# State-space recurrence in chunks of four tokens instead of token by token

**Profiler page.** How to read it: one execution, slowest core, us unless ns; L and a number is a source line. 1 busy time by engine, 2 the same in 40 slices (tenths; PEclk the granted TensorE clock), 3 DMA queues, 4 the chain that set the end, 5 groups by cost and what they waited for, 6 DMA issues and landing times.

```text
span 1633.6 us, 21456 instructions
## 1 busy us (share of the span) xinstructions
PE 1499.7 (92%) x7404; PEld 1200.4 (73%) x7404; DVE 1360.8 (83%) x1464; ACT 934.7 (57%) x1058; POOL 318.7 (20%) x225
## 2 busy tenths in 40 slices
PE   3797979999978796999999999999999999999696
PEld 0676568986766556888888888887887887888485
DVE  7998657644459857999999999999999999999997
ACT  2111243333410114887887887887878878878485
POOL 5377069202037501000000000000000000002600
PEclk9998989999989897999999999999999999999999
DMA  9463458796922024999999999999999999999891
GB/s 358 142 224 128 138 189 288 256 314 230 330 82 78 26 78 157 387 395 344 387 401 346 387 397 347 387 396 348 387 390 353 388 390 348 389 387 355 312 374 76
DMA packets 221173, 477.25 MB, mean 292 GB/s; under 512 B 7840, under 2 KB 40768, under 8 KB 221120
## 3 DMA queue, kind: packets, MB, share of 16 engines
q1 hardware_dynamic: 216336, 460.39, 77.8%
q0 software_dynamic: 4496, 15.75, 2.4%
q10 hardware_dynamic: 288, 0.42, 0.1%
HBM read 469.70 MB, written 6.83 MB: 292 GB/s over the span
## 4 chain that ended last, share of the span: by engine, by line
PE 76%; DVE 16%; issue 3%; ACT 2%; POOL 1%; DMA 1%; DVEq 0%; ACTq 0%; POOLq 0%
PE ps L1558 12%; PE ps L1560 12%; PE ps L1559 12%; PE ps L1573 6%; PE ps L1575 5%; PE ps L1574 5%; PE ps L1383 3%; DVE xn L966 2%; PE ps L1450 2%; PE ps L1454 2%; PE ps L1452 2%; DVE w_lo L1196 2%; PE ps L1253 2%; PE ps L1309 2%; PE ps L1586 1%
## 5 line engine op out<-in xcount | busy, mean ns | idle before, releaser
L1196 DVE TENSOR_TENSOR w_lo<-ring,w_hi 128x1024 fp32r<-128x1024 f32 x672 | 825.0, 1250 | 57.1 <-ACT w_hi L776 24.6
L776 ACT CAST w_hi<-ring 128x1024 fp32r<-128x1024 f32 x672 | 706.3, 1054 | 201.2 <-PE ps L1560 126.4
L1558 PE MATMUL ps<-w_hi,hg_hi 128*128 128x512 f32 x896 | 354.0, 395 | 15.0 <-DVE w_lo L1196 12.9
L1560 PE MATMUL ps<-w_lo,hg_hi 128*128 128x512 f32 x896 | 349.4, 390 | 0.0
L1559 PE MATMUL ps<-w_hi,hg_lo 128*128 128x512 f32 x896 | 349.0, 389 | 0.0
L1558 PEld LDWEIGHTS ps<-w_hi,hg_hi 128*128 128x128 f32 x896 | 168.2, 188 | 53.3 <-DVE w_lo L1196 17.6
L1560 PEld LDWEIGHTS ps<-w_lo,hg_hi 128*128 128x128 f32 x896 | 168.1, 188 | 35.8
L1559 PEld LDWEIGHTS ps<-w_hi,hg_lo 128*128 128x128 f32 x896 | 168.4, 188 | 33.6
L1573 PE MATMUL ps<-w_hi,eT_hi 128*128 128x512 f32 x448 | 178.6, 399 | 5.3 <-DVE w_lo L1196 5.2
L1575 PE MATMUL ps<-w_lo,eT_hi 128*128 128x512 f32 x448 | 174.8, 390 | 0.0
L1574 PE MATMUL ps<-w_hi,eT_lo 128*128 128x512 f32 x448 | 174.5, 390 | 0.0
(11 more groups left out here) (280 smaller groups left out, 1928.9 us busy)
## 6 DMA issues: line engine op xcount, KB each, us to landing
ring<-moe_gate_dram SPq DMA_DIRECT2D x112, 1024.0 KB, 9.4
ring<-moe_up_dram SPq DMA_DIRECT2D x112, 1024.0 KB, 9.2
ring<-moe_down_dram SPq DMA_DIRECT2D x112, 1024.0 KB, 6.5
ring<-w_ada_dram SPq DMA_DIRECT2D x48, 1024.0 KB, 8.0
ring<-w_gate_dram SPq DMA_DIRECT2D x11, 1024.0 KB, 8.1
ring<-w_up_dram SPq DMA_DIRECT2D x11, 1024.0 KB, 5.5
ring<-w_down_dram SPq DMA_DIRECT2D x11, 1024.0 KB, 9.7
ring<-w_in_dram SPq DMA_DIRECT2D x10, 1024.0 KB, 10.0
```

The source lines that it names most:

```text
L776: nc.scalar.copy(w_hi[(U0 + u) % SPLITS][:], ring[:, n % SLOTS, UNIT * (u % 2):UNIT * (u % 2) + UNIT]).then_inc(e_high, 1)
L1196: TTo(w_lo[(U0 + u) % SPLITS][:], ring[:, n % SLOTS, UNIT * (u % 2):UNIT * (u % 2) + UNIT], w_hi[(U0 + u) % SPLITS][:].bitcast(F32), ALU.s ...
L1558: M(bank, hg_hi[:, kk, :], hi[:, part], start=(kk == 0), stop=False)
L1560: ins = M(bank, hg_hi[:, kk, :], lo[:, part], start=False, stop=(kk == KC - 1))
```

**Old kernel.**

| | us |
|---|---|
| median of 3 runs | 1636.08 (1635.79 to 1639.28) |
| profiled execution, its time / its span | 1635.42 / 1633.6 |
| layer 0: last piece of the first hT on the chain starts | 59.87 |
| layer 0: hT on TensorE, mixer | 60 to 214 |
| layer 0: dense feed-forward, end of its last matmul | 454.7 |
| layer 1: mixer | 468 to 615 |
| layer 1: experts | from 637 to the end |

**Reference program.**

```python
mod = silu(c) @ w_ada[l] + b_ada[l]
h = modulate(rms_norm(x, norm_mix_g[l]), sh_m, sc_m)
proj = h @ w_in[l]                    # u 512 | q 512 | k 128 | v 128
# s5_mixer: 32 groups of 16 channels, 64 complex states each
lam_bar = exp(lam * step)
b_bar = ((lam_bar - 1.0) / lam)[..., None] * b
bu = einsum('gph,blgh->blgp', b_bar, u)
state[t] = lam_bar * state[t-1] + bu[t]      # associative_scan over 256 tokens
y = einsum('ghp,blgp->blgh', c, states).real + d_skip * u
y = gelu(y);  y = y * sigmoid(y @ w_glu)
# attention with sinks, RMS norms, w_out
x = x + g_m * (concat(y_ssm, y_attn) @ w_out[l])
x = x + g_f * f(modulate(rms_norm(x, norm_ffn_g[l]), sh_f, sc_f))
```

**Patch.** Four consecutive tokens become one chunk, and the scan runs over 64 chunks. u is projected with the tokens of a chunk in four groups of 32 partitions (`project_u`: 32-column weights taken from hT with a stride of four tokens), and VectorE's block transpose turns it into U: four tokens times 32 channels in the partitions, 64 chunks in the free dimension. Three kinds of matrices are built from powers of lam_bar: W1 (b times powers, transposed by TensorE) feeds the state of a chunk's end; CW (c times powers) reads the state of the chunk before out to each of the four tokens; TP (products of c, powers and b, with d_skip on its diagonal) holds what the tokens of a chunk give each other. There are two halves of eight state tiles instead of eight rounds of two, and the turning back is done by VectorE. The tables have 64 columns instead of 256. In layer 0 the powers of b and c are made by VectorE; in layer 1 they are made by GpSimd during layer 0's feed-forward part, in whose down projection TensorE makes TP and after which it makes W1. The skip is part of TP, so gelu reads PSUM. Units are q, k and v only; in layer 1 they alternate between two banks. The host pads b to 32 columns. The order of the streamed w_ada and w_in chunks in layer 0 is changed slightly.

```diff
-GT = P // GROUP
+LCH = 4
+NSC = T // LCH
...
+        W1 = place("W1", [P, PAIRS, 2, P], offset=r_split)
...
+        TP = place("TP", [P, PAIRS, LCH, 32], offset=r_tab + 24576)
+        CW = place("CW", [P, LCH + 1, 2, PAIRS, 32], offset=r_blk)
...
-        UNITS = [("u", 0), ("u", 1), ("u", 2), ("u", 3), ("q", 0), ("q", 1), ("q", 2), ("q", 3),
-                 ("v", 0), ("k", 0), ("v", 1), ("v", 2)]
+        UNITS = [("q", 0), ("q", 1), ("q", 2), ("q", 3), ("k", 0), ("v", 0), ("v", 1), ("v", 2)]
...
         def double(ops, l, m, part, link, tmp):
             n = 1 << m
-            wide = lambda v: v[:, m, l, :].unsqueeze(2).to_broadcast([P, PAIRS, n])
+            wide = lambda v: v[:, m + 2, l, :].unsqueeze(2).to_broadcast([P, PAIRS, n])
...
+        def power_step(ops, link, dst, src, tmp, scale, turn):
+            _, _, q, n = dst.shape
+            over = lambda v: v.unsqueeze(2).to_broadcast([P, q, n])
+            ops.tensor_tensor(dst, src, scale.unsqueeze(3).to_broadcast([P, 2, q, n]), ALU.mult)
+            ops.tensor_tensor(tmp[:, 0], src[:, 1], over(turn[0]), ALU.mult)
+            link(ops.tensor_tensor(tmp[:, 1], src[:, 0], over(turn[1]), ALU.mult))
+            return ops.tensor_tensor(dst, dst, tmp, ALU.add)
...
+        def b_chain(ops, link, l):
+            by_h = lambda v: v[:].rearrange("p m (q h) -> p m q h", h=32)
+            src = by_h(b_raw[l])
+            ops.tensor_copy(b_pow[:, :, :, LCH - 1, :], src)
+            for i in range(LCH - 2, -1, -1):
+                dst = b_pow[:, :, :, i, :]
+                ins = power_step(ops, link, dst, src, by_h(b_tmp[l]), lam(l), (lis[:, l, 1, :], lis[:, l, 2, :]))
+                if i:
+                    link(ins)
+                src = dst
+            ins.then_inc(b_made, 1)
+        def c_chain(ops, eng, link, l, powers):
+            for k in powers:
+                if k:
+                    turn, scale = (lis[:, l, 0, :], lis[:, l, 1, :]), lam(l)
+                else:
+                    turn, scale = (sv["nki"][:, l, :], sv["nki"][:, l, :]), kap[:, l]
+                by_h = lambda v: v[:].rearrange("p m (q h) -> p m q h", h=GROUP)
+                power_step(ops, link, by_h(c_pow[l][k + 1]), by_h(c_pow[l][k]), by_h(chain_t), scale,
+                           turn).then_inc(x_made, 1)
+                eng.wait_ge(x_made, 6 * l + k + 1)
...
+            def spread_c(l, k):
+                pool.wait_ge(x_made, 6 * l + k + 1)
                 if l:
-                    pool.wait_ge(e_free, SPLITS + 4 * GG)
-                pool.dma_start(bcs[:], bc[l]).then_inc(bc_in, 16)
+                    pool.wait_ge(a_split, 2 * k + 2)
+                v = c_pow[l][k + 1][:].rearrange("p m (q h) -> p m q h", h=GROUP)
+                link(nc.gpsimd.memset(CW[:, k], 0.0))
+                link(nc.gpsimd.tensor_copy(CW[0:64, k, :, :, 0:GROUP], v[0:64]))
+                nc.gpsimd.tensor_copy(CW[64:P, k, :, :, GROUP:32], v[64:P]).then_inc(cw_ready, 1)
+                pool.wait_ge(cw_ready, (LCH + 1) * l + k + 1)
...
-                nc.gpsimd.tensor_tensor(re, zr, cs, ALU.mult)
-                link(nc.gpsimd.tensor_tensor(im, zi, sn, ALU.mult))
-                link(nc.gpsimd.tensor_tensor(re, re, im, ALU.subtract))
-                ins = nc.gpsimd.tensor_tensor(im, zr, sn, ALU.mult)
-                if l == 0:
-                    ins = nc.gpsimd.tensor_tensor(st_t[j % 2][:], zi, cs, ALU.mult)
-                link(ins)
-                nc.gpsimd.tensor_tensor(im, im, st_t[j % 2][:], ALU.add).then_inc(rotated, 1)
             nc.gpsimd.memset(zeros[:], 0.0).then_inc(zeros_set, 1)
             pool.wait_ge(params_in, 16)
...
+            pool.wait_ge(tp_psum, 2)
+            pool.wait_ge(bc_in, 64)
+            b_chain(nc.gpsimd, link, 1)
+            c_chain(nc.gpsimd, pool, link, 1, range(LCH + 1))
+            spread_skip(nc.gpsimd, 1)
+            pool.wait_ge(x_made, 12)
+            pool.wait_ge(tp_psum, 2)
+            first_columns(nc.gpsimd, 1, link, range(6), tab_t[1]).then_inc(table1, 1)
+            for k in range(LCH + 1):
+                spread_c(1, k)
+                if k == 2:
+                    clear_products(1)
+            pool.wait_ge(e_free, U0 + SPLITS)
+            spread_decay(1)
             nc.gpsimd.memset(kz[:], 0.0).then_inc(kz_zero, 1)
-            for j in range(8):
-                turn_back(1, j)
...
+            def w1_copy(n):
+                act.wait_ge(w1_psum, n + 1)
+                src = ps[:, 2:6, :].rearrange("p b n -> p (b n)")
+                dst = W1[:, 8 * (n % 2):8 * (n % 2) + 8].rearrange("p q m s -> p (q m s)")
+                for part in (slice(0, 1024), slice(1024, 2048)):
+                    ins = nc.scalar.copy(dst[:, part], src[:, part])
+                ins.then_inc(w1_out, 1)
+            def tp_copy(l, r, bank):
+                act.wait_ge(tp_psum, 2 * l + r + 1)
+                act.wait_ge(tp_zero, l + 1)
+                src = ps[:, bank:bank + 2, :].rearrange("p b (q d n) -> p (b q) d n", d=LCH, n=32)
+                for i in range(LCH):
+                    rows = slice(32 * i, 32 * i + 32)
+                    ins = nc.scalar.copy(TP[rows, 8 * r:8 * r + 8, i:LCH, :], src[rows, :, 0:LCH - i, :])
+                ins.then_inc(tp_out, 1)
...
             state_scalars()
-            link(first_columns(V, 0, link, range(5), tab_t[0]))
+            dve.wait_ge(bc_in, 32)
+            b_chain(V, link, 0)
             norm(0)
-            link(first_columns(V, 0, link, range(5, 6), tab_t[0]))
+            link(first_columns(V, 0, link, range(4), tab_t[0]))
             for l in range(DEPTH):
                 if l == 0:
                     dve.wait_ge(const_in, 16)
                     take(0, 0)
-                    first_columns(V, 0, link, range(6, 7), tab_t[0]).then_inc(table0, 1)
                     for cg in range(1, 4):
                         take(0, cg)
                     finish_mod(0, 0)
                 modulate(2 * l)
+                def turn_u(j):
+                    dve.wait_ge(u_psum, 2 * l + j + 1)
+                    for t in range(TT):
+                        ins = V.transpose(U[:, 8 * j:8 * j + 8, 32 * t:32 * t + 32], ps[:, 6 + j, T * t:T * t + T])
+                    ins.then_inc(u_turned, 1)
                 if l == 0:
-                    dve.wait_ge(table0, 1)
-                    double(V, 0, 7, "cos", link, tab_t[0]).then_inc(table0_cos, 1)
-                    dve.wait_ge(table0_cos, 1)
-                    dve.wait_ge(table0_sin, 1)
-                if l:
+                    link(first_columns(V, 0, link, range(4, 6), tab_t[0]))
+                    c_chain(V, dve, link, 0, range(2))
+                    turn_u(0)
+                    c_chain(V, dve, link, 0, range(2, LCH + 1))
+                    spread_skip(V, 0)
+                    turn_u(1)
+                else:
+                    turn_u(0)
+                    turn_u(1)
                     dve.wait_ge(table1, 1)
-                def skip(u):
-                    dve.wait_ge(y_psum, 8 * l + 2 * u + 2)
-                    d0 = PRM["d_skip"][0] + u
-                    STT(yT[:, u, :], uT[:, u, :], prms[:, l, d0:d0 + 1], ps[:, Y_BANK[u % 2], 0:T],
-                        ALU.mult, ALU.add).then_inc(y_skip, 1)
-                for j in range(8):
-                    b = 2 + 2 * (j % 2)
-                    re, im = (ps[:, b + m, :].rearrange("p (q n) -> p q n", q=2) for m in (0, 1))
-                    cs, sn = cos_t[:, 2 * j:2 * j + 2, :], sin_t[:, 2 * j:2 * j + 2, :]
-                    zr, zi = z_re[j % 2], z_im[j % 2]
-                    dve.wait_ge(bu_psum, 8 * l + j + 1)
-                    if 8 * l + j >= 2:
-                        dve.wait_ge(rotated, 8 * l + j - 1)
+                flat = lambda v, h: v[:, 8 * h:8 * h + 8, :].rearrange("p q n -> p (q n)")
+                def scan_half(h):
+                    re, im = ps[:, 2 + h, :], ps[:, 4 + h, :]
+                    cs, sn, zr, zi, sr, si = (flat(v, h) for v in (cos_t, sin_t, z_re, z_im, s_re, s_im))
+                    dve.wait_ge(bu_psum, 2 * l + h + 1)
+                    if 2 * l + h:
+                        dve.wait_ge(rotated, 2 * l + h)
                     TTo(zr, re, cs, ALU.mult)
                     link(TTo(rot_a[:], im, sn, ALU.mult))
-                    link(TTo(zr, zr, rot_a[:], ALU.add))
+                    TTo(zr, zr, rot_a[:], ALU.add)
                     TTo(zi, im, cs, ALU.mult)
                     TTo(rot_b[:], re, sn, ALU.mult).then_inc(bu_used, 1)
-                    dve.wait_ge(bu_used, 8 * l + j + 1)
+                    dve.wait_ge(bu_used, 2 * l + h + 1)
                     link(TTo(zi, zi, rot_b[:], ALU.subtract))
-                    for q in range(2):
-                        decay = sv["dec"][:, l, 2 * j + q:2 * j + q + 1].to_broadcast([P, T])
-                        for v in (zr, zi):
```

(234 more changed lines are left out.)

215 lines of the change are left out of this document (111 added, 104 removed).

**Estimate beforehand.** The prediction took TensorE to replace VectorE as the mixers' bound. Layer 1 -22 us, layer 0 -8, feed-forward stage +19 and W1 +1 summed to -10, giving 1626 us, range 1606 to 1642.

**Outcome.** The edit saved 3.2% of the run time.

The changed kernel takes 1583.12 us (median, 1582.48 to 1587.89) against 1635.93 us: 52.8 us less, ratio 0.9684 with a 95% interval of 0.9667 to 0.9700. The profiled execution has a span of 1580.6 us, 53.0 less than the 1633.6 before.

A forecast was written before the change was run, and what follows sets the result against it.

The forecast's parts named there:

- VectorE binds before, two halves of about 11 us remain, TensorE becomes the bound.: Layer 1's mixer: VectorE's eight rounds fill nearly all of 96 us; two of about 11 us remain, then TensorE binds.
- TensorE's list in layer 1: Layer 1's mixer, TensorE's work: u 14.6 us, drives 2 x 3.8, q, k and v 24, scores 4, besides the read-outs.
- Four read-outs of 96 small passes: Layer 1's mixer, TensorE: passes with 32-column weights at 30 to 60 ns, about 5 us a read-out, 20 in all.
- Fill and waits.: Layer 1's mixer: TensorE's 70 us of work plus an unpriced fill, with about 22 us saved in the layer.
- Layer 0: hT 15 us earlier, the end of the mixer 8 us.: Layer 0's mixer: hT about 15 us before 59.9, the end from 164.1 to about 156, so 8 us saved.
- The early hT came from VectorE no longer waiting for GpSimd.: Start of layer 0: VectorE no longer makes tables against GpSimd, where a 32-column add took 3.58 us; hT about 15 us sooner.
- The price in the feed-forward stage: 19 us.: Feed-forward stage, TensorE nearly always busy: layer 1's two TP rounds, each with a 3 us ScalarE copy, lose 19 us.
- W1, the matrices that feed the states, made behind the feed-forward stage: 1 us.: After the feed-forward stage: the W1 rounds hide mostly under the residual update and cost 1 us.
- The other side, 75 ns a small pass and 1660 us.: Both layers: 1344 read-out and TP passes at 75 ns instead of 50 add 34 us, near 1660 us; slower had 0.17.

**Why the direction was right and the size wrong.**

The main cause of the 52.8 us: with four tokens to a chunk, both engines that bound the mixers have less to do. VectorE's eight rounds of rotation and scan over 256 tokens took 77.7 us in layer 1; two halves of 10.3 us each, with the turning back in them, do the same. TensorE's drives and read-outs fell by 14.6 us in layer 1. Layer 1 went from 114.9 to 72.6 us between its transposes and its output projection, and no VectorE operation is left in its chain. Layer 0's mixer gave 16.2 us and an earlier first hT (the transposed input of the projections) 17.2; the feed-forward stage and the W1 matrices took back 22.6. What shows the cause:

- VectorE's part is the sum of its own work and of what it lost beside GpSimd's turning back (the rotation of the scanned states by the cos and sin tables). With the turning moved to VectorE and everything else as before, layer 1 took 115.0 us, the kernel 1634.06 against 1635.91 us: moving it gains next to nothing. With the turning left out, a round took 6.45 us instead of 10.1, layer 1 fell by 21.5 us and layer 0 by 11.6, and TensorE's list bound most of layer 1. The chunks get there with the turning kept, since it has a quarter of the columns.
- The chunks brought 42.3 us in layer 1, 20.8 more than leaving the turning out. Most of that is TensorE's list: 13.1 us for drives and read-outs in place of 27.7.
- TensorE binds layer 1 now: 8.2 us more of VectorE work in that mixer did not lengthen it (56.7 us from the u projection to the GLU either way).

No run changed the length of a chunk alone, with the rest of the kernel kept, so in layer 0 only the 11.6 us of the run without the turning tell VectorE's share of the gain from the rest.

The prediction, step by step:

- **VectorE binds before, two halves of about 11 us remain, TensorE becomes the bound.** Right in layer 1: a half took 10.3 us. In layer 0 only nearly so: the c powers on VectorE are the chain until 65.3 us, and 8.2 us more work in its halves made the mixer 7.0 us longer.
- **TensorE's list in layer 1: 14.6 us for u, 7.6 for the drives, 24 for q, k and v, 4 for the scores.** Right: 14.5, 7.3, 23.3 and 3.7 us.
- **Four read-outs of 96 small passes, 30 to 60 ns a pass, 20 us in all.** This is the step that failed. They took 5.8 us, 15 ns a pass. The passes go round four groups of 32 output partitions, which overlap in this order; with one group after another a pass took 41 ns and the kernel 19.8 us more. The forecast had 117 ns a pass for 128-column weights, whose quarter, 29 ns, is the low end of its estimate; it has no term for groups that overlap. The trace of the kernel before held the right price. Its modulation products (L1253), also with 32-column weights in four groups, ran 16 passes of 512 columns in 1.85 us, 116 ns each, where the output projection's passes of 512 columns (L1383) took 432 ns (rows below the list). The 116 ns for 512 columns, scaled to 64, are 14.5 ns.
- **Fill and waits.** The forecast left about 4 us; there was 1 us. Layer 1 gave 42.3 us where 22 were forecast: of the 20.3 us between, 14.2 are the read-outs, 2.8 the fill, 1.4 the other matmuls, and 1.9 the GLU's matmuls, which took 9.06 us before, at a granted clock of 0.79 after TensorE had waited for the last turned states, and 7.17 us now, at 1.00.
- **Layer 0: hT 15 us earlier, the end of the mixer 8 us.** hT came 17.2 us earlier, right. The end came 33.4 us earlier. Two TP rounds, the products that hold what the tokens of a chunk give each other, took 4.4 us each, not 7 to 9, and four read-outs 5.8 us, not 20: some 21 of the 25 us missed, the same mis-sized term.
- **The early hT came from VectorE no longer waiting for GpSimd.** Right in kind: with part of GpSimd's work put behind it, hT came at 47.2 us instead of 59.9 in the kernel before. But alone it brought nothing (the kernel took 8.4 us more, as the sin table came later). The other 4.5 us, down to 42.7, no run isolates; the traces show that in that run VectorE still made 7.3 us of tables (six operations on 1024 columns) ahead of the modulation columns, and that the changed kernel, with smaller tables, has it wait for TensorE there. The Trainium skill, page "SBUF — State Buffer", section SBUF: two separate sides, calls the port pair that the two engines share an exclusive lock that one instruction holds to its end; the trace agrees: an addition of eight columns took 3.07 us beside a GpSimd operation of 3.60 us, both ending at 56.0 us, and 0.17 us without one.
- **The price in the feed-forward stage: 19 us.** Right in sum, 19.1 us, but by luck. Its parts were two rounds of 4.5 us, two waits of 2.9 us for ScalarE's copies, and about 4.5 us for matmuls at a lower clock behind the waits, which the forecast had not counted and which filled the gap left by cheaper rounds. With the wait for these copies put later this stage took 8.5 us less, the whole kernel 5.0.
- **W1, the matrices that feed the states, made behind the feed-forward stage: 1 us.** It cost 3.5 us: ScalarE's copies delayed the first square of the norm.
- **The other side, 75 ns a small pass and 1660 us.** The opposite happened.

From the chain of waits of the kernel before, the modulation products and the output projection:

```profile
83.88 1.85 PE ps L1253 x16
...
595.00 17.29 PE ps L1383 x40
```

The forecast's total is thus wrong in the main by one price, that of a small matmul in four column groups: 50 ns was taken in 1344 passes, where a read-out's pass took 15 ns and a TP round's 31. With these the same sum comes to about 1588 us. That this is so near 1583 is partly luck: the feed-forward stage and W1 would then be about 8 us too low in it, the two mixers and the first hT about 13 us too high.

**What to carry to other kernels.**

Price small matmuls by the way in which their column groups run together, from a row of the same kernel that has that form: time of the group over its passes, scaled by columns, not by the weight load alone. When a recurrence binds an engine by the length of its scans, several tokens to a chunk trade vector work for small matrix products; here these took even less of TensorE (13.1 us for 27.7 in layer 1), as they too have a quarter of the columns. A copy that TensorE must wait for in a bound stage costs twice, here 2.9 us of wait and about 2.2 us by the clock after it; put the wait ahead of the next write to the same bank.

**What the runs showed of the hardware.**

- A pass of 63 or 64 columns took 114 ns with 128-column weights (the drives, 7.29 us for 64), 41 ns with 32-column weights in one column group after another, and 14.5 ns with the passes going round the four groups. The Trainium skill, page "TensorE: Matmul & The Clock Gate", section LDWEIGHTS (loading the stationary operand), puts the load of weights in ns at their columns over 1.2. By that an estimate for 128 columns is 107 ns; the drives' 114 ns agree nearly.
- After TensorE had idled 2.9 us for a copy, its granted clock was 0.56 in the next 3 us (near the lower level, 1.2 GHz) and 1.00 again 5 us after the wait; a matmul of 512 columns took 0.43 us instead of 0.23.
- GpSimd's turning back slowed VectorE's rounds of layer 1 (four scans 4.42 us instead of 2.45), and yet VectorE doing it all alone took as long: 10.56 us a round against 10.1.
